# Third block's linear attention: states, outputs and norms as one program, head by head, beside eight gate rows

### What does this kernel compute?

```python
def _gla_scan(q, k, v, log_g, s0):          # chunks of 128 tokens, per head
    def step(S, inp):
        qi, ki, vi, gi = inp
        b = jnp.cumsum(gi, axis=1)
        b_last = b[:, -1]
        ...
        att = jnp.einsum('bthk,bshk,btshk->bhts', qi, ki, decay)
        o = jnp.einsum('bhts,bshv->bthv', att, vi) + jnp.einsum('bthk,bhkv->bthv', qi * jnp.exp(b), S)
        S_new = jnp.exp(b_last)[..., None] * S + jnp.einsum(
            'bshk,bshv->bhkv', ki * jnp.exp(b_last[:, None] - b), vi)
        return S_new, o

def _mixer(parts, lp, init, conv_fn):
    q, k, v, r, lr_f, lr_b, z, xs, bm, cm, dt_f, dt_b, gate_a, gate_b = parts   # columns of one projection
    o_a, st_af, st_ab = _bidir(_gla_scan, (gq, gk, gv, lg_f), (gq, gk, gv, lg_b), init[0], init[1])
    o_a = rms_norm_3(o_a, lp['gla_norm_w']) * jax.nn.silu(r).reshape(Bn, L, GLA_HEADS, GLA_DV)
    y_a = o_a.reshape(Bn, L, GLA_V) @ lp['w_pa']
    ...
    o_b, st_bf, st_bb = _bidir(_ssd_scan, (x_f, sb, sc, a_f), (x_b, sb, sc, a_b), init[2], init[3])
    ...
    merged = jax.nn.sigmoid(gate_a) * y_a + jax.nn.sigmoid(gate_b) * y_b
    return merged @ lp['w_out'], ...
```

### What was edited?

The load, stage_gla_states, stage_gla_out and its norm become one program, stage_third_gla, that works head by head: transposes of the weighted keys, six state products and six updates for the head, a row of the projection, then the head's outputs; squares and sums of the head ahead are taken on the way. The outputs are scaled and gated straight from PSUM, and the norm is applied at the end from a PSUM bank. Eight of the sixteen gate rows move from the front of the projection to this program, so that the rows of the context program are 8 tanh and 16 silu (before 16 tanh and 8 silu), those of the gates program 8 silu and 2 conv (before 10 silu), and stage_third_levels has 22 conv rows (before 6 silu and 24 conv); the order of the weight pieces follows. The first tiles of the state-space layer (x, b, c, the cumulated steps, start states, e) are issued by SyncE in the new program, into tiles that outlive it. Lines that are only removed are left out of the diff.

```diff
@@ -3466,129 +3466,260 @@
                     rows_.tensor(pe, upto(i))
 
 
-def stage_gla_states(nc, core, q, k, b, v_tok, start, states):
-def stage_gla_out(nc, core, b, v_tok, states, attn, y):
...
+def stage_third_gla(nc, core, feed, h, ps, jobs, tiles, merged, ssm):
+
+    dram = core.dram
+    v_tok, b, attn = tiles
+    q, k = merged[:, 0:4], merged[:, 4:8]
+    k_tok = merged[:].rearrange("p (h d) (c n) -> p h d c n", h=4, c=4)
     with ExitStack() as ctx:
+        s = core.scope(nc, ctx, "mix")
+        rows_ = Rows(nc, core, s, feed, h, ps[:, 0:2], jobs)
+        kd, edge = s.sb("kd", [P, 4, 2, T]), s.sb("edge", [P, 2, 4, 4])
+        states = s.sb("states", [P, 2, 2, 4, 256])
+        sq, mean = s.sb("sq", [P, 2, T]), s.sb("mean", [P, T])
+        many = len(jobs)
+        (picked, diffed, exped, weighted, scaled, turned, copied, product_, advanced, mixed, gained, squared, summed,
+         meaned, inverted, rooted, wide, normed) = (s.sem(n) for n in (
+             "picked", "diffed", "exped", "weighted", "scaled", "turned", "copied", "product", "advanced", "mixed",
+             "gained", "squared", "summed", "meaned", "inverted", "rooted", "wide", "normed"))
+        start_in, r_in = [s.sem(f"start_in{n}") for n in range(2)], [s.sem(f"r_in{n}") for n in range(4)]
+
+        def now(d, i):
+            return 3 - i if d else i
+
         with nc.Block() as block:
+            @block.sync
+            def _(sp):
+                def load_start(hd):
+                    if hd >= 2:
+                        sp.wait_ge(mixed, 2 * (hd - 1))
+                    for d in range(2):
+                        sp.dma_start(states[:, hd % 2, d, now(d, 0)], dram["start"][4 * d + hd]
+                                     ).then_inc(start_in[hd % 2], 16)
+
+                for hd in range(2):
+                    load_start(hd)
+                ssm.load_x(sp, 0, 0)
+                ssm.load_x(sp, 0, 1)
+                ssm.load_b(sp, 0)
+                rows_.sync(sp, 2)
+                for hd in range(4):
+                    sp.wait_ge(turned, 2 * hd + 2)
+                    sp.dma_start(kd[:, hd], rows(dram["z"][Z3["r"] + 2 * hd * P:Z3["r"] + 2 * (hd + 1) * P])
+                                 ).then_inc(r_in[hd], 16)
+                    rows_.sync(sp, 3 + hd)
+                    if hd < 2:
+                        load_start(hd + 2)
+                rows_.sync(sp, many - 1)
+                sp.wait_ge(mixed, 8)
+                ssm.load_c(sp, 0)
+                ssm.load_cum(sp, 0, 0)
+                ssm.load_cum(sp, 0, 1)
+                rows_.sync(sp, many + 1)
+                ssm.load_cum(sp, 0, 2)
+                ssm.load_cum(sp, 0, 3)
+                ssm.load_start(sp, 0)
+                ssm.load_e(sp, 0, 0)
+                rows_.all_stored(sp)
+
+            @block.gpsimd
+            def _(pool):
+                feed.split_lo(pool, feed.index(*jobs[-1][:2]) + feed.cut)
+
+            @block.tensor
+            def _(pe):
+                def turn(hd, d):
+                    n = 2 * hd + d
+                    pe.wait_ge(weighted, d + 1)
+                    if n:
+                        pe.wait_ge(copied, n)
+                    for c in range(4):
+                        at = slice(c * P, (c + 1) * P)
+                        last = nc.tensor.transpose(ps[:, 2, at], kd[:, hd, d, at], core.ident[:])
+                    last.then_inc(turned, 1)
+
+                def products(hd):
+                    pe.wait_ge(copied, 2 * hd + 2)
+                    for m in range(6):
+                        n, i, d = 6 * hd + m, m // 2, m % 2
+                        if n >= 2:
+                            pe.wait_ge(advanced, n - 1)
+                        nc.tensor.matmul(ps[:, 6 + d, :256], k_tok[:, hd, d, now(d, i)],
+                                         v_tok[:, now(d, i), hd * 256:(hd + 1) * 256], start=True, stop=True
+                                         ).then_inc(product_, 1)
+
+                def mix(hd):
+                    pe.wait_ge(advanced, 6 * hd + 6)
+                    pe.wait_ge(scaled, 2)
+                    for e in range(2):
+                        n = 2 * hd + e
+                        if n >= 2:
+                            pe.wait_ge(gained, n - 1)
+                        to = slice(hd * 256 + e * P, hd * 256 + (e + 1) * P)
+                        for c in range(4):
+                            at = slice(c * P, (c + 1) * P)
+                            nc.tensor.matmul(ps[:, 4 + e, at], v_tok[:, c, to], attn[:, hd, c], start=True, stop=False)
+                            for d in range(2):
+                                last = nc.tensor.matmul(ps[:, 4 + e, at], states[:, hd % 2, d, c, e * P:(e + 1) * P],
+                                                        b[:, d, hd, at], start=False, stop=d == 1)
+                        last.then_inc(mixed, 1)
+
+                def sums(hd):
+                    for e in range(2):
+                        pe.wait_ge(squared, 2 * hd + e + 1)
+                        last = nc.tensor.matmul(ps[32 * hd:32 * hd + 32, 3], core.ones[:, 48:80], sq[:, e],
+                                                start=e == 0, stop=e == 1)
+                    last.then_inc(summed, 1)
+
+                rows_.tensor(pe, 2)
+                turn(0, 0)
+                turn(0, 1)
+                for hd in range(4):
+                    products(hd)
+                    if hd < 3:
+                        turn(hd + 1, 0)
+                    rows_.tensor(pe, 3 + hd)
+                    if hd < 3:
+                        turn(hd + 1, 1)
+                    if hd:
+                        sums(hd - 1)
+                    mix(hd)
+                rows_.tensor(pe, many - 1)
+                sums(3)
+                rows_.tensor(pe, many)
+                pe.wait_ge(rooted, 1)
+                pe.wait_ge(advanced, 24)
+                pe.wait_ge(gained, 8)
+                for hd in range(4):
+                    nc.tensor.matmul(ps[:, 4 + hd], core.pick[:, hd], mean[:], start=True, stop=True).then_inc(wide, 1)
+
+            @block.scalar
+            def _(act):
+                a = nc.scalar
+
+                def square(hd):
+                    for e in range(2):
+                        n = 2 * hd + e
+                        act.wait_ge(mixed, n + 1)
+                        if hd:
+                            act.wait_ge(summed, hd)
+                        a.activation(sq[:, e], ps[:, 4 + e], ACT.Square).then_inc(squared, 1)
+
+                for d in range(2):
+                    act.wait_ge(diffed, d + 1)
+                    a.activation(kd[:, :, d], kd[:, :, d], ACT.Exp).then_inc(exped, 1)
+                    a.activation(b[:, d], b[:, d], ACT.Exp).then_inc(exped, 1)
+                rows_.scalar(act, 1)
+                a.activation(edge[:], edge[:], ACT.Exp).then_inc(exped, 1)
+                rows_.scalar(act, 2)
+                for hd in range(4):
+                    rows_.scalar(act, 3 + hd)
+                    square(hd)
+                rows_.scalar(act, many - 1)
+                act.wait_ge(inverted, 1)
+                a.activation(mean[:], mean[:], ACT.Sqrt).then_inc(rooted, 1)
+                rows_.scalar(act, many + 1)
+
             @block.vector
             def _(dve):
                 v = nc.vector
+
+                def copy(hd):
+                    for d in range(2):
+                        dve.wait_ge(turned, 2 * hd + d + 1)
+                        v.tensor_copy(k_tok[:, hd, d].rearrange("p c n -> p (c n)"), ps[:, 2]).then_inc(copied, 1)
+
+                def advance(hd):
+                    dve.wait_ge(start_in[hd % 2], 32 * (hd // 2 + 1))
+                    if hd >= 2:
+                        dve.wait_ge(mixed, 2 * (hd - 1))
+                    for m in range(6):
+                        n, i, d = 6 * hd + m, m // 2, m % 2
+                        dve.wait_ge(product_, n + 1)
+                        if i:
+                            dve.wait_ge(advanced, n - 1)
+                        v.scalar_tensor_tensor(out=states[:, hd % 2, d, now(d, i + 1)],
+                                               in0=states[:, hd % 2, d, now(d, i)],
+                                               scalar=edge[:, d, hd, now(d, i):now(d, i) + 1], in1=ps[:, 6 + d, :256],
+                                               op0=ALU.mult, op1=ALU.add).then_inc(advanced, 1)
+
+                def gain(hd):
+                    dve.wait_ge(r_in[hd], 16)
+                    for e in range(2):
+                        n = 2 * hd + e
+                        dve.wait_ge(mixed, n + 1)
+                        dve.wait_ge(squared, n + 1)
+                        v.scalar_tensor_tensor(out=merged[:, n], in0=ps[:, 4 + e], scalar=core.v("gla_norm_w", e),
+                                               in1=kd[:, hd, e], op0=ALU.mult, op1=ALU.mult).then_inc(gained, 1)
+
                 for d in range(2):
```

(171 more changed lines are left out.)

57 lines of the change are left out of this document (removed).

### Where does the old version spend its time?

How to read it: one execution, slowest core, us unless ns; L and a number is a source line. 1 busy time by engine, 2 the same in 40 slices (tenths; PEclk the granted TensorE clock), 3 DMA queues, 4 the chain that set the end, 5 groups by cost and what they waited for, 6 DMA issues and landing times. The chain is left out here.

```text
span 3743.6 us, 44769 instructions
## 1 busy us (share of the span) xinstructions
PE 3299.8 (88%) x17808; PEld 2646.6 (71%) x17808; DVE 2127.4 (57%) x2550; ACT 1254.7 (34%) x1908; POOL 1309.0 (35%) x609
## 2 busy tenths in 40 slices
PE   7989998999898898988999788887976767789997
PEld 5767776888766678867888577656865646668885
DVE  6375955888755584445656546455985665541112
ACT  4223343323244322333323332333442354332222
POOL 3324343444332234343444343225630101134442
PEclk9989998999999999999999899988998878899998
DMA  3213353474332255443343223323322544322221
GB/s 112 85 60 118 122 175 122 155 250 149 128 104 79 95 140 161 145 150 130 126 172 105 94 82 119 117 76 108 110 101 83 165 141 152 121 82 88 103 83 69
DMA packets 237103, 447.07 MB, mean 119 GB/s; under 512 B 59632, under 2 KB 119728, under 8 KB 230112
## 3 DMA queue, kind: packets, MB, share of 16 engines
q1 hardware_dynamic: 229824, 433.73, 34.9%
q10 hardware_dynamic: 7072, 10.49, 0.7%
HBM read 394.78 MB, written 49.37 MB: 119 GB/s over the span
## 5 line engine op out<-in xcount | busy, mean ns | idle before, releaser
L356 POOL TENSOR_TENSOR third_feed_lo<-third_feed_raw,third_feed_hi 128x1024 fp32r<-128x1024 f32 (+3 forms) x191 | 441.5, 2314 | 999.5 <-ACT third_feed_hi L349 986.3
L356 POOL TENSOR_TENSOR second_feed_lo<-second_feed_raw,second_feed_hi 128x1024 fp32r<-128x1024 f32 (+3 forms) x182 | 404.6, 2224 | 667.2 <-ACT second_feed_hi L349 638.0
L356 POOL TENSOR_TENSOR first_feed_lo<-first_feed_raw,first_feed_hi 128x1024 fp32r<-128x1024 f32 (+4 forms) x182 | 394.7, 2172 | 601.4 <-ACT first_feed_hi L349 591.6
L349 ACT ACTIVATE third_feed_hi<-third_feed_raw 128x1024 fp32r<-128x1024 f32 (+3 forms) x191 | 190.9, 1001 | 306.1 <-PE ffn_low L275 79.1
L273 PE MATMUL third_in_ps<-third_in_h_hi,third_feed_hi 128*128 128x512 f32 (+1 forms) x584 | 242.7, 416 | 38.6 <-DVE third_in_h_lo L2982 19.2
L349 ACT ACTIVATE second_feed_hi<-second_feed_raw 128x1024 fp32r<-128x1024 f32 (+3 forms) x182 | 173.9, 956 | 211.1 <-PE ffn_low L275 70.8
L274 PE MATMUL third_in_ps<-third_in_h_lo,third_feed_hi 128*128 128x512 f32 (+1 forms) x584 | 235.2, 403 | 0.0
L273 PE MATMUL mixer_acc<-first_h_hi,first_feed_hi 128*128 128x512 f32 x544 | 224.4, 412 | 12.2 <-DVE first_h_lo L428 7.4
L275 PE MATMUL third_in_ps<-third_in_h_hi,third_feed_lo 128*128 128x512 f32 (+1 forms) x584 | 234.6, 402 | 0.0
L349 ACT ACTIVATE first_feed_hi<-first_feed_raw 128x1024 fp32r<-128x1024 f32 (+4 forms) x182 | 168.4, 929 | 192.9 <-PE mixer_acc L275 66.1
L518 DVE SCALAR_TENSOR_TENSOR ffn_ada_sum<-ffn_ada_w,cond,ffn_ada_sum 128x512 f32<-128x512 f32 x196 | 218.9, 1133 | 4.0
(11 more groups left out here) (772 smaller groups left out, 8339.9 us busy)
## 6 DMA issues: line engine op xcount, KB each, us to landing
third_feed_raw<-in_stream SPq DMA_DIRECT2D x156, 512.0 KB, 3.3
second_feed_raw<-in_stream SPq DMA_DIRECT2D x130, 512.0 KB, 3.4
first_feed_raw<-in_stream SPq DMA_DIRECT2D x120, 512.0 KB, 3.3
ffn_ada_w<-in_w_ada SPq DMA_DIRECT2D x48, 1024.0 KB, 5.1
ssm_seg<-scratch_cum SPq DMA_DIRECT2D x32, 512.0 KB, 6.5
scratch_gates<-mixer_gate ACTq DMA_DIRECT2D x32, 256.0 KB, 2.1
mix_gin<-scratch_gates SPq DMA_DIRECT2D x32, 256.0 KB, 3.0
ssm_e<-scratch_ecum SPq DMA_DIRECT2D x64, 128.0 KB, 4.3
```

The costliest lines, as they stand in the source:

```text
L349: self.nc.scalar.activation(self.hi[:, p % self.cut, :n], self.raw[:, p % self.deep, :n], ACT.Copy).then_inc(self.cut_hi, 1)
L356: eng.tensor_tensor(self.lo[:, p % self.cut, :n], self.raw[:, p % self.deep, :n], self.hi[:, p % self.cut, :n].bitcast(F32), ALU.subtract) ...
```

### What were the times without the change?

| | |
|---|---|
| median of three runs | 3735.53 us (3728.41 to 3740.5) |
| the profiled execution | 3745.38 us, span 3743.6 us, granted clock 0.935 |
| TensorE, VectorE, ScalarE, GpSimd busy | 88%, 57%, 34%, 35% |
| stage_third_levels: its first exponential | starts at 2561.2 us |
| last matmul of a row in stage_third_levels | starts at 2784.68 us |
| issue of the load of the start states | 2792.10 us |
| first instruction of stage_gla_states | 2797.72 us |
| first matmul of stage_gla_out | 2830.24 us |
| last VectorE operation of the attention's end | starts at 2874.59 us, 4.42 us long |
| first DMA issue, first matmul of stage_third_ssm | 2879.50 us, 2883.41 us |

### Faster or slower?

Change in run time: -0.27%.

The changed kernel took 3724.97 us, the median of 11 runs (3718.51 to 3733.45); the kernel before, beside it, took 3737.6 us (11 runs). The ratio is 0.9973, with a 95% interval of 0.9961 to 0.9984: some 10 us faster (0.27%), where 21 us were forecast. The profiled execution has a span of 3717.0 us, with TensorE 89% busy, VectorE 57%, ScalarE 34% and GpSimd 36%, and a granted clock of 0.941.

The account below looks back on a forecast made before the run. The levels program, bounded by TensorE (145 of 150 us busy), was to become about as much VectorE's. The terms 35 - 21 + 7 + 3 - 3 made 21 us faster: 3714 us, range 3692 to 3738.

Parts of the forecast that it names:

- The one program with the moved rows: Levels, attention, context and gates programs: 35 us given back, 21 us more, 3 us charged; 11 us gained.
- 35 back in the levels program: Levels program: eight rows of 44 us leave, but only 35 us come back, as VectorE loses about 15 us.
- 21 more in the attention: New attention program: some 120 us against the 99 of before, 21 us more.
- 3 for the kinds of rows: Context and gates programs: silu and conv rows replace tanh rows, about 15 us more VectorE work, mostly idle time; 3 us charged.
- The early loads and a steadier clock: State-space layer's loads ahead save an estimated 7 us in all, and a steadier clock 3 us.
- 4 us were counted twice: State-space program's start: early loads save 4 us from first issue to first matmul, part of their 7 us.
- the 3 us of the clock: A steadier TensorE clock was to save 3 us.
- The 99 us without a row: From the levels program's last row to the state-space program: some 99 us (2785 to 2883) in which TensorE has no row.
- Later waits for the early loads: State-space program: some later waits on the same burst saved, within the 7 us estimated for the early loads.

### Why was the prediction wrong by half: the right direction, two terms counted too high?

The prediction said 21 us faster; the change gave about 10 (ratio 0.9973, interval 0.9961 to 0.9984; 0.9968 on a second chip). Its sum had two halves, and both came out at about half. The one program with the moved rows was to give 11 us (35 back in the levels program, 21 more in the attention, 3 for the kinds of rows); with the early loads undone the kernel gained 6 us (0.9984, interval 0.9974 to 0.9994). The early loads and a steadier clock were to add 10 us (7 and 3); they added 4 to 6 (from 0.9984 to 0.9973 and 0.9968, with intervals that overlap). The step that failed is this second pair of terms: 4 us were counted twice and the 3 us of the clock were not there. In the first half two costs were larger than foreseen: in the trace of that kernel the levels program gave back 37.0 us, the attention cost 23.2 and the kinds of rows 8.1 (3.2 to 8.1 between the kernels with that order), which leaves 5.7.

**The main cause.** The gain is that of the one program and of the early loads; the rows moved into the gap pay for nothing. With the one program alone the kernel took 0.9984 of the time before. With the early loads added it took 0.9959. With the moved rows added in place of the loads it stayed at 0.9984, and with both it is at 0.9973 and 0.9968, whose intervals (0.9956 to 0.9984 together) overlap that of the kernel without the moved rows (0.9946 to 0.9972). In the traces eight rows lengthen the attention's program from 82.3 to 114.2 us (31.9), shorten the levels program from 236.1 to 200.8 (35.3), and bring silu and conv rows in place of tanh rows into the context and gates programs, for 4 us (298.1 us on average in the four profiled kernels with that order, 293.9 in the three without): 31.9 - 35.3 + 4.2 = about 1 us, nothing. The 4.2 is the least certain of the three: one kernel with the new order has 295.3 us there, the others 298.2 to 300.3.

**Why eight rows of 44 us cover only 12 us of idle time.** Head by head, the attention already keeps TensorE busy: without rows, 45.2 of 51.4 us in its middle. Only its first 16.6 us, a chain of VectorE and ScalarE in which TensorE has 2.2 us of work, and its last 14 us (7 us idle) have room, so 32 of the 44 us come on top. The 99 us without a row looked like room because nobody had put the attention's own matmuls side by side; the one program does, and uses a part of the gap itself (87.4 to 82.2 us).

**The levels program: right.** The prediction gave back 35 us of 44 since VectorE loses only 15 us there. Measured are 36.2 us (237.0 to 200.8), with VectorE now at 97.0 and TensorE at 102.2 of 106 us: two engines near their limit at once, so that fewer rows no longer shorten it by their full price.

**The new attention program: its length right, its parts less so.** From the last row of the levels program to the first matmul of the state-space layer, some 120 us were foreseen and 121.3 measured (2745.6 to 2866.9 us). Against the 98.3 us of before (2785.1 to 2883.4) that is 23 us more, 21 foreseen. That the sum fits is in part luck: TensorE is busy 99 us instead of 92 (rows and own matmuls), and idle less.

**The first mis-sized term: 4 us counted twice.** The prediction compared 120 us of after with 99 of before. The 99 us ran up to the first matmul of the state-space program and so held its wait of 3.9 us for the first tile; the 120 us of after held no such wait. The 4 us were then saved once more in the term for the early loads.

**The second: the clock, 3 us foreseen, none measured.** The first row of the state-space program takes 6.7 us before (2885.99 to 2892.67 us, to the end of its last matmul) and 6.7 us after (2869.43 to 2876.11), where 23 distances of 0.23 us and a last matmul of 0.39 us would be 5.7. TensorE idles 6.25 us between the two programs in the changed kernel too, and the stretch around that change (2863.0 to 2873.4 us) has a granted clock of 0.67. What the clock did inside the attention is part of the 121.3 us above. Matmuls start 0.43 us apart right behind the gap and 0.23 us apart in the rest of the same row: the clock's two levels, 1.2 and 2.4 GHz. The Trainium skill says in "TensorE: Matmul & The Clock Gate", Part 1, that the array runs at half its clock by default and that sustained work releases it; the trace agrees.

**The other terms.** The change of row kinds was charged 3 us; the traces average 4.2. Later waits for the early loads were valued at 3 us (7 less the 4); TensorE's wait for the state-space layer's third x tile alone was 6.2 us before, 6.9 and 7.2 us in the two kernels without early loads, and none after. From the start of the levels program to the first matmul of the state-space program the two traces differ by 13.2 us (328.3 and 315.1), so with the measured terms put in, 13.2 + 8.6 - 4.2 is 17.6 us, where 8.6 is the state-space program's 12.5 us less the first wait of 3.9. With the predicted 3 us in place of 8.6 it is 12. The timed medians say 12.6 us (3737.6 against 3724.97) and the ratio says 10, so that the agreement of the 12 is no proof of the 3.

**What the early loads are worth.** They show at the start of the state-space program, in every trace alike: the third of its rows of 24 matmuls starts 29.8 to 31.8 us after the program begins in the four kernels without early loads, and 18.0 to 18.2 us in the three with them; its ninth row starts at 139.9 to 141.8 us and at 129.9 to 131.3, a lead of 9 to 12 us. Of these, 3.6 us are paid back at the end of the attention's program where the moved rows stand (114.2 against 110.6 us), and nothing where they do not (82.3 against 82.2). The timed ratios agree: 4 to 6 us with the moved rows, 9 us without them (from 0.9984 to 0.9959, whose intervals, 0.9975 to 0.9992 and 0.9946 to 0.9972, are apart).

**What stays open.** The traces of the change show 15.5 and 19.0 us less in the four programs, the timed ratios 10 and 12 us. The profile has one execution of each kernel, and over its whole length the state-space program without early loads took 404.1, 408.6, 410.1 and 414.4 us, with them 396.0, 396.1 and 397.5: what spreads it behind the ninth row was not found. Nor is it settled whether the moved rows cost a little, as 0.9959 against 0.9973 and 0.9968 would have it; that they gain nothing is what the runs show.

### What carries over to other kernels?

Before work is moved into a gap, take the gap's own matmuls together: the room is what stays idle once its chain is laid out well. Here it lay at the head and the end of the program (14 and 7 us), not in the middle, where independent heads follow each other (6 of 51 us). Ask the same of the place that the work leaves: the levels program gave back 35 us for 44 us of rows. A loads-ahead change is read from one place: which engine waits for a DMA at the start of the next program, and whether a burst of large transfers stands ahead of the small tile that it needs. When a sum compares a stretch with its successor, name the two instructions that bound it, so that a wait inside is not saved twice.

### What did the runs show of the hardware?

A small transfer behind a burst is late twice, at its issue and on its way. The third x tile of 256 KB goes into the place of the first, which was free at 2893.1 us, when TensorE had transposed it. SyncE issued it at 2895.23 us, since its queue still held the burst, and TensorE could start on it at 2902.49 us only, 7.3 us after the issue.

```profile
2881.30 6.48 SPq L3803 DMA_DIRECT2D ssm_seg<-scratch_cum  x4
2887.82 3.11 SPq L3810 DMA_DIRECT2D ssm_states<-scratch_s  x2
2890.97 2.61 SPq L3818 DMA_DIRECT2D ssm_e<-scratch_ecum  x4
2893.63 1.08 SPq L3702 DMA_DIRECT2D sq<-scratch_gates  x2
2894.75 0.43 SPq L340 DMA_DIRECT2D third_feed_raw<-in_stream  x1
2895.23 1.17 SPq L3788 DMA_DIRECT2D ssm_x<-scratch_xbc  x2
...
2902.49 1.97 PE L3934 MATMUL ssm_ps<-ident,ssm_x 128*128 128x128 f32 x8 [6.19 <-DMA ssm_x<-scratch_xbc]
```

These lines are of the kernel before: SyncE's queue needs 14 us (2881.30 to 2895.23) to issue the 13 transfers that they show ahead of that tile, and the core's DMA engines are 91% busy from 2880.0 to 2902.5 us. With the early loads the same tile is issued at 2876.57 us, as soon as its place is free, and lands 2.7 us later; the idle time of TensorE ahead of it is 0.0 us. So the queue cost about 2 of the 6.2 us and the slower transfer the rest. Two issues of the changed kernel:

```profile
2862.59 3.60 SPq L3722 DMA_DIRECT2D shared_spare<-scratch_ecum  x4
...
2876.57 0.81 SPq L3702 DMA_DIRECT2D ahead_x<-scratch_xbc  x2
```

The first tiles show the plain case: before, the state-space program began at 2879.49 us and its first matmul at 2883.41; with their loads issued in the program ahead, it began at 2866.83 and the matmul at 2866.88. The Trainium skill says in "DMA: Bandwidth & Descriptors", Rules for kernel authors, to issue a DMA early and to wait for it late, so that its setup overlaps with the computing; the trace agrees.

The issues themselves have a price too: in the changed kernel the last four early loads start at 2862.59 us and take 3.60 us (the first line above), so the program ends at 2866.8 us, 3.8 us after VectorE is done (its last eight operations start at 2858.17 and take 4.87 us); with the early loads undone that program was 3.6 us shorter (110.6 against 114.2).

Some programs that were not changed were equal to 0.1 us in all seven traces (the third block's merge at 49.4 us), others were not: one of the second block took 157.0 to 161.8 us, and the one at the beginning of the third block 147.8 to 151.6. A difference of 5 us between two single traces says nothing on a change until it is found in a program that the change touches, at a wait that the change removes.
